# A two-layer encoder on one core: another order of transfers and products in the convolution, and products of the identity in TensorE's pauses

**Profile.** One profiled execution on the slowest core, in us unless ns is written; L12 is line 12 of the kernel. 1 busy time (PEld: TensorE's weight loads), 2 busy tenths in 40 slices (PEclk: granted clock), 3 DMA queues, 4 the chain that ended last, 5 costly groups with the idle time before them and its releaser, 6 DMA issues.

```text
span 1459.0 us, 18832 instructions
## 1 busy us (share of the span) xinstructions
PE 1378.7 (94%) x6882; PEld 703.8 (48%) x6882; DVE 541.6 (37%) x1205; ACT 279.9 (19%) x555; POOL 34.5 (2%) x45
## 2 busy tenths in 40 slices
PE   5988989999999999999959888999999999999996
PEld 2435445454544544445438644554454544545443
DVE  1357353233232332323346963433223232232323
ACT  1026321111111111111123441111111111111111
POOL 2011000000000000000010000000000000000000
PEclk8999999999999999999989988999999999999998
DMA  8969974999999999999982146689999999999991
GB/s 336 376 210 323 353 283 185 391 421 421 421 422 422 422 422 422 422 422 422 421 320 88 59 173 258 248 333 407 415 413 417 409 414 418 417 408 412 415 415 51
DMA packets 82329, 510.93 MB, mean 350 GB/s; under 512 B 16958, under 2 KB 19053, under 8 KB 23657
## 3 DMA queue, kind: packets, MB, share of 16 engines
q1 hardware_dynamic: 80441, 507.81, 85.8%
q10 hardware_dynamic: 1472, 2.24, 0.4%
q0 software_dynamic: 368, 0.25, 0.2%
HBM read 507.20 MB, written 3.06 MB: 350 GB/s over the span
## 4 chain that ended last, share of the span: by engine, by line
PE 77%; DVE 6%; DMA 2%; issue 1%; ACT 0%; SPq 0%; DVEq 0%; ACTq 0%
PE bank L1691 31%; PE bank L1732 16%; PE bank L1670 9%; PE bank L1562 9%; DVE W L1997 4%; PE bank L1594 2%; PE bank L2150 2%; PE bank L1712 2%; PE bank L1700 1%; DMA ring<-in_pw_w 1%; PE bank L1637 1%; DMA W<-in_sh_w_down 1%; PE bank L2080 1%; PE bank L1703 1%; PE bank L2094 0%
## 5 line engine op out<-in xcount | busy, mean ns | idle before, releaser
L1732 PE MATMUL bank<-ring,W 128*64 128x512 f32 x1056 | 241.1, 598 | 1.2 <-DVE W L1487 1.2
L1691 PE MATMUL bank<-ring,W 128*64 128x512 f32 x1088 | 239.4, 592 | 1.9 <-DVE W L1440 0.9
L1691 PE MATMUL bank<-ring,hT 128*64 128x512 f32 x1024 | 225.2, 592 | 0.0
L1499 DVE SCALAR_TENSOR_TENSOR split<-bank,W,split 128x512 fp32r<-128x512 f32 x132 | 99.0, 750 | 192.1 <-ACT split L1311 187.5
L1472 DVE TENSOR_TENSOR W<-W,bank 128x256 f32<-128x256 f32 x66 | 41.2, 624 | 337.1 <-ACT W L1300 337.1
L1562 PE MATMUL bank<-pick,split 128*128 128x256 f32 x1088 | 162.0, 292 | 0.0
L1691 PEld LDWEIGHTS bank<-ring,W 128*64 128x64 f32 x1088 | 79.5, 137 | 155.5 <-issue 155.5
L1691 PEld LDWEIGHTS bank<-ring,hT 128*64 128x64 f32 x1024 | 73.5, 137 | 146.2 <-issue 146.2
L1670 PE MATMUL bank<-split,pickT 128*128 128x512 f32 x528 | 140.6, 408 | 3.3 <-DVE split L1499 3.3
L1562 PEld LDWEIGHTS bank<-pick,split 128*128 128x128 f32 x1088 | 138.5, 191 | 1.0 <-issue 1.0
L1311 ACT ACTIVATE split<-bank,W 128x512 fp32r<-128x512 f32 x132 | 90.7, 687 | 251.2 <-PE bank L1732 251.2
(11 more groups left out here) (273 smaller groups left out, 1016.7 us busy)
## 6 DMA issues: line engine op xcount, KB each, us to landing
ring<-in_exp_w_gate SPq DMA_DIRECT2D x132, 1024.0 KB, 11.1
ring<-in_exp_w_up SPq DMA_DIRECT2D x132, 1024.0 KB, 13.2
ring<-in_exp_w_down SPq DMA_DIRECT2D x132, 1024.0 KB, 11.4
ring<-in_ada_w SPq DMA_DIRECT2D x40, 1024.0 KB, 6.7
W<-in_ada_w SPq DMA_DIRECT2D x8, 1024.0 KB, 16.4
ring<-in_pw_w SPq DMA_DIRECT2D x4, 2048.0 KB, 14.1
ring<-in_w_in SPq DMA_DIRECT2D x4, 1952.0 KB, 13.9
ring<-in_w_out SPq DMA_DIRECT2D x1, 4096.0 KB, 16.0
```

The costliest lines, as they stand in the source:

```text
L1499: dve.scalar_tensor_tensor(O_lo[:, cols], banks[6 + h][:, :], gslot[:, 0:1], O_hi[:, cols].bitcast(F32), ALU.mult, ALU.subtract).then_inc( ...
L1691: last = pe.matmul(banks[4][64 * b:64 * b + 64, :], xgT[v][:, k, c0:c0 + 64], gu(slot(2 * u + b), k), start=(k == 0), stop=(k == KC - 1))
L1732: last = pe.matmul(banks[6 + h][64 * b:64 * b + 64, :], UT[:, j, 64 * b:64 * b + 64], down(slot(2 * u + b), j, h), start=(j == 0), stop=(j ...
```

**Starting point.**

| what | value |
|---|---|
| time, median of 3 runs | 1458.91 us (1455.89 to 1460.62) |
| the profiled execution: its own time | 1461.08 us |
| the profiled execution: its span | 1459.0 us |
| mean granted TensorE clock | 0.973 of full |
| busy: TensorE, VectorE, ScalarE | 1378.7, 541.6, 279.9 us |
| share of the chain that ended last: TensorE, VectorE, transfers | 77%, 6%, 2% |
| moved from and to HBM | 507.20 and 3.06 MB, 350 GB/s |
| convolution: pw1_low asked for, first product starts | 752.17, 766.23 us |
| convolution: first gated chunk on VectorE, last tap's reader | 778.41, 852.05 us |

**Task.**

```python
def reference(x, c, ...):
    c_act = jax.nn.silu(c)
    for l in range(DEPTH):                                   # 2
        mod = (c_act @ ada_w[l] + ada_b[l])[:, None, :]      # [1024] @ [1024, 6144]
        sh1, sc1, g1, sh2, sc2, g2 = jnp.split(mod, 6, axis=-1)
        h = rms_norm(x, norm1_w[l]) * (1 + sc1) + sh1
        if l % 2 == 0:
            mix = attention_mixer(h, ...)                    # h @ w_in, two kinds of heads, @ w_out
        else:
            mix = conformer_conv(h, ...)
        x = x + g1 * mix
        h = rms_norm(x, norm2_w[l]) * (1 + sc2) + sh2
        x = x + g2 * moe_ffn(h, ...)                         # router, 64 experts, shared expert
    return x

def conformer_conv(h, pw1_w, pw1_b, dw_w, dw_b, ln_w, ln_b, pw2_w, pw2_b):
    a = h @ pw1_w + pw1_b                                    # 1024 -> 2048
    g = a[..., :D_MODEL] * jax.nn.sigmoid(a[..., D_MODEL:])
    y = lax.conv_general_dilated(g, dw_w[:, None, :], ...,   # width 31, each channel for itself
                                 feature_group_count=D_MODEL) + dw_b
    y = jax.nn.silu(layer_norm(y, ln_w, ln_b))
    return y @ pw2_w + pw2_b
```

**Patch.**

`keep_busy` issues products of the identity with itself into a bank that nothing reads at the time. They are put at eight places: three at the start of attention, two inside `turn_rows` between the two rows (ends of attention and of the convolution), one ahead of the turn after layer 0's experts, and two in the convolution. In the convolution, the transfer of `pw1_low` is asked for ahead of the small rows and `PW2` only once all of pw1 is there; ScalarE runs one sigmoid on a column ahead of the first gate; `units(0, 4)` and `depthwise(7)` come ahead of the mean's additions for chunks 6, 3 and 7; the router's and shared expert's weights of layer 1 are asked for ahead of the first pair of experts instead of behind it and the last addition to X; the temporary of the last step is in Y instead of Ysq.

```diff
@@ -225,8 +225,15 @@
             wait_norm(dve, s, "rstd", t + 1)
             dve.tensor_scalar(XN[:, t, :], X[:, t, :], rstd[:, t:t + 1], None, ALU.mult).then_inc(s["xn"][0], 1)
 
-        def turn_rows(pe, s, first_bank):
+        def keep_busy(pe, bank, n):
+
+            for _ in range(n):
+                pe.matmul(bank[:, P:2 * P], ident, ident, start=True, stop=True)
+
+        def turn_rows(pe, s, first_bank, between):
             for t in range(TT):
+                if t == 1:
+                    keep_busy(pe, banks[first_bank], between)
                 wait_norm(pe, s, "xn", t + 1)
                 for k in range(KC):
                     last = pe.transpose(banks[first_bank + k // 2][:, (k % 2) * T + t * P:(k % 2) * T + (t + 1) * P],
@@ -884,7 +891,11 @@
                     for k in range(KC):
                         last = pe.transpose(banks[5][:, 16 * k:16 * k + 16], norm_rows[:, k::KC], ident[0:16, 0:16])
                     last.then_inc(rows_turned, 1)
-                    multiply_units(pe, 3, KC, banks[7], c_rep0)
+                    multiply_units(pe, 3, 6, banks[7], c_rep0)
+                    keep_busy(pe, banks[4], 11)
+                    multiply_units(pe, 6, 7, banks[7], c_rep0)
+                    keep_busy(pe, banks[4], 3)
+                    multiply_units(pe, 7, KC, banks[7], c_rep0)
                     pe.wait_ge(row_copied, 1)
 
                     for k in range(KC):
@@ -892,6 +903,7 @@
                             last = pe.matmul(banks[6][64 * h:64 * h + 64, k:2 * KC:KC], row0[:, k::KC],
                                              ident[:, 32 * h:P:64], start=True, stop=True)
                     last.then_inc(picked, 1)
+                    keep_busy(pe, banks[4], 6)
 
                     def project(t, n, k0, k1):
                         c0, w = PROJ_COLS[n]
@@ -1069,7 +1081,7 @@
                                 last = pe.matmul(banks[2 * t + h][:, :], catT[:, k, t * P:(t + 1) * P],
                                                  WOUT[:, k, 512 * h:512 * h + 512], start=(k == 0), stop=(k == KC - 1))
                             last.then_inc(mix_done, 1)
-                    turn_rows(pe, nx, 4)
+                    turn_rows(pe, nx, 4, 12)
 
 
 
@@ -1764,7 +1776,8 @@
                         last.then_inc(mid_summed, 1)
                     if nx:
                         pe.wait_ge(gated, 4)
-                        turn_rows(pe, nx, 0)
+                        keep_busy(pe, banks[7], 14)
+                        turn_rows(pe, nx, 0, 0)
             mem.close()
 
 
@@ -1790,11 +1803,13 @@
         def load_conv_weights(sp, low):
             v = pw1_w[0].rearrange("(p k) n -> p k n", k=KC)
             if low:
+                sp.dma_start(pw1_low, v[:, PW1_HIGH:KC]).then_inc(pw1_in, 16)
                 sp.dma_start(conv_rows[0:2, :], pw1_b[0].rearrange("(s n) -> s n", s=2)).then_inc(cvec_in, 16)
                 sp.dma_start(conv_rows[2:2 + CONV_W, :], dw_w[0]).then_inc(cvec_in, 16)
                 for a, src in enumerate((dw_b, conv_ln_w, conv_ln_b)):
                     sp.dma_start(conv_rows[2 + CONV_W + a:3 + CONV_W + a, :], src).then_inc(cvec_in, 16)
-                sp.dma_start(pw1_low, v[:, PW1_HIGH:KC]).then_inc(pw1_in, 16)
+
+                sp.wait_ge(pw1_in, 64)
                 sp.dma_start(PW2, pw2_w[0].rearrange("(k p) n -> p k n", k=KC)).then_inc(pw2_in, 16)
             else:
                 for k in range(0, PW1_HIGH, 2):
@@ -1834,6 +1849,7 @@
             PE_CHUNKS = KC - VEC_CHUNKS
             GROUPS_OF_4 = 8
             shifted_act, shifted_dve = sem("shifted_act"), sem("shifted_dve")
+            table_set = sem("table_set")
             wS = carve(PE_CHUNKS * 32).rearrange("p (m j i) -> p m j i", m=PE_CHUNKS, j=GROUPS_OF_4)
             eye = carve(32)
             GS = copies.rearrange("p (b i t) -> p b i t", b=PE_CHUNKS, i=4)
@@ -1842,7 +1858,7 @@
 
             PW1_ORDER = [0, 1, 4, 2, 5, 3, 6, 7]
             PLACE = [PW1_ORDER.index(m) for m in range(KC)]
-            Y_ORDER = [0, 1, 4, 2, 5, 3, 6, 7]
+            Y_ORDER = [0, 1, 4, 2, 5, 6, 3, 7]
             UNIT_BUFS = 6
             unit_in = [sem(f"unit_in{i}") for i in range(UNIT_BUFS)]
             unit_used = sem("unit_used")
@@ -1869,9 +1885,12 @@
                         sp.dma_start(unit_buf(i), units[:, i]).then_inc(unit_in[i % UNIT_BUFS], 16)
                     sp.wait_ge(unit_used, KC)
                     sp.wait_ge(mod_in, 48)
+
+                    sp.wait_ge(act_ready, KC)
+                    sp.wait_ge(row_stored, 16 * 6)
+                    sp.wait_ge(x_added, 1)
+                    load_router(sp, 1)
                     load_first_pair(sp, 1, 1)
-                    sp.wait_ge(x_added, 2 * TT)
-                    load_router(sp, 1)
 
                 @block.gpsimd
                 def _(pool):
@@ -1922,6 +1941,8 @@
                         act.wait_ge(glu_ready, PLACE[m] + 1)
                         shifted(m, 0, 4)
 
+                    act.activation(sig[:, 1, 0:1], ident[:, 0:1], ACT.Sigmoid).then_inc(table_set, 1)
+                    act.wait_ge(table_set, 1)
                     act.wait_ge(pads_clear, 2)
                     gate(0)
                     gate(1)
@@ -2057,7 +2078,7 @@
                         for h in range(2):
                             cols = slice(512 * h, 512 * h + 512)
                             dve.wait_ge(pw2_done, 2 * t + h + 1)
-                            tmp = Ysq.rearrange("p m t -> p (m t)")[:, 512 * (2 * t + h):512 * (2 * t + h + 1)]
+                            tmp = Y.rearrange("p m t -> p (m t)")[:, 512 * (2 * t + h):512 * (2 * t + h + 1)]
                             own.link(dve.tensor_tensor(tmp, banks[4 + 2 * t + h][:, :], gate_bc[:, cols], ALU.mult))
                             dve.tensor_tensor(X[:, t, cols], X[:, t, cols], tmp, ALU.add).then_inc(x_added, 1)
                         row_mean(dve, nx, t)
@@ -2071,6 +2092,7 @@
                         last = pe.transpose(banks[7][:, k * CONV_ROWS:(k + 1) * CONV_ROWS],
                                             conv_rows[:, k * P:(k + 1) * P], ident[0:CONV_ROWS, 0:CONV_ROWS])
                     last.then_inc(rows_turned, 1)
+                    keep_busy(pe, banks[6], 3)
                     pe.wait_ge(pw1_in, 64)
                     def pw1(m):
                         for s in range(2):
@@ -2115,6 +2137,7 @@
                     depthwise(5)
                     pe.wait_ge(cvec_ready, 1)
                     pw1(7)
+                    keep_busy(pe, banks[1], 14)
                     depthwise(6)
 
                     pe.wait_ge(c_rep_ready, 2)
@@ -2130,18 +2153,19 @@
                                                  stop=(i == KC - 1))
                             last.then_inc(unit_used, 1)
 
-                    for m in Y_ORDER[:-2]:
+                    for m in Y_ORDER[:-3]:
                         add_to_mean(m)
+                    pe.wait_ge(glu_ready, PLACE[3] + 1)
+                    units(0, 4)
                     depthwise(7)
-                    for m in Y_ORDER[-2:]:
+                    for m in Y_ORDER[-3:]:
                         last = add_to_mean(m)
                     last.then_inc(mean_done, 1)
-                    units(0, 3)
                     for m in range(KC):
                         pe.wait_ge(csq_ready, 2 * m // KC + 1)
                         last = pe.matmul(banks[1][:, 0:T], ones, Ysq[:, m], start=(m == 0), stop=(m == KC - 1))
                     last.then_inc(var_done, 1)
-                    units(3, KC)
+                    units(4, KC)
                     pe.wait_ge(pw2_in, 16)
                     for t in range(TT):
                         for h in range(2):
@@ -2150,7 +2174,7 @@
                                 last = pe.matmul(banks[4 + 2 * t + h][:, :], S[:, k, t * P:(t + 1) * P],
                                                  PW2[:, k, 512 * h:512 * h + 512], start=(k == 0), stop=(k == KC - 1))
                             last.then_inc(pw2_done, 1)
-                    turn_rows(pe, nx, 0)
+                    turn_rows(pe, nx, 0, 12)
             mem.close()
 
         with phase("attention"):
```

**Predicted.** The change was taken to act only in pauses and serial stretches around the two expert stages, with VectorE's taps critical in the convolution. Terms of 20.6 us less 2.6 us gave 18 us, so 1441 us, range 1433 to 1451 us.

**Effect.** Change in run time: -0.71%.

| | before | after |
|---|---|---|
| time, median of 8 runs | 1458.61 us (1455.89 to 1460.62) | 1448.89 us (1442.50 to 1449.91) |
| span of the profiled execution | 1459.0 us | 1446.8 us |
| mean granted clock | 0.973 | 0.986 |

The ratio is 0.9929, with a 95% interval of 0.9912 to 0.9947: the change makes the kernel 9.7 us, or 0.7%, faster by the medians. The two profiled executions lie 12.2 us apart: the one of the kernel before took 1461.08 us, 2.5 us above its median, so the stretches of the two profiles add up to more than the 9.7 us.

The account below looks back on a forecast made before the run.

Parts of the forecast that it names:

- depthwise(7) ahead of the last tap: Convolution, behind VectorE's taps: depthwise(7), 5.88 us behind the last tap, would mostly run before it; counted as 4.5 us.
- two additions: Convolution, behind the taps: two additions and then all of depthwise(7), 5.88 us, were said to follow the last tap.
- The second router and the shared expert: Before the second experts: 3 us from shorter idle time and slow work at the router, 1.8 us from asking earlier for sh_w_down.
- Full clock at the first pw1 product and the sigmoid table loaded ahead: Convolution's start, ahead of VectorE's tap chain: about 3 us from full clock and 1.3 us from the table loaded ahead.
- `pw1_low` sooner: Convolution's start: the half of pw1 asked for first no longer shares the queues with PW2, about 1 us.
- The first projection: Start of attention, at clock 0.50 after a pause: inserted products shorten the idle time and win back 3 us.
- The first router: Ahead of the first experts: 3 us by analogy with the second router, as its turn has the same code.
- The expert loops keep TensorE busy at full clock and should keep their length: Both expert stages: loops unchanged in length, so what ends earlier before a loop comes off the end.
- 2.6 us that were set aside: Taken off the sum for inserted products that run late at the lower clock and delay the turn, and slack elsewhere.
- The strongest way to the other side: Clock falls between inserted products, delaying turns and first products 1 to 2 us each; convolution's gain lost; about 1463 us.

**Why the prediction came out as it did.**

The forecast was 1441 us, 18 us faster, in a range of 1433 to 1451 us. Measured were 1448.89 us, 9.7 us faster. The direction and the range held, half of the gain did not.

The main cause of the gain is the new order at two places. With the order behind the taps and the order of the router's loads both put back, and all inserted products kept, the kernel took 1453.64 us: only 3.1 us of the 9.7 us were left. With the new order and no inserted product it took 1450.47 us, 6.6 us faster than before. The inserted products are no bystanders: added alone to the kernel before they gave 5.0 us (interval 2.2 to 7.9 us). By the medians the two gains overlap, 6.6 and 5.0 us against 9.7 us, though their intervals leave that open.

- depthwise(7) ahead of the last tap, forecast as 4.5 us because it would mostly run before that tap: from the last tap to the second product 19.48 us became 15.02 us, a gain of 4.46 us. The size is right and the mechanism is not. TensorE was at the four units until 846.5 us, so depthwise(7) started only 0.97 us before the last tap ended, and 2.67 of its 3.64 us still follow it. Half of the gain, 2.24 us, is clock: behind the last tap, after a pause of 3.90 us, it ran at 0.50 and took 5.88 us; now it follows dense work and runs at 1.00. That is no gift of the inserted products, as it takes 3.64 us in the kernel without them too, and 5.40 to 6.08 us in the kernels that have them and the old order. The number came out by luck. In all four kernels with the new order centring, the subtraction of the mean, starts 4.2 to 4.9 us behind the last tap, in all four with the old one 8.0 to 8.6 us. (Of the "two additions" that the forecast has ahead of depthwise(7) there is one, in two passes.)
- The second router and the shared expert, forecast as 3 us of clock and 1.8 us of waiting: from the turn to the first routed expert it went from 36.24 to 31.32 us, 4.92 us. The size is right, but the two are no two separate terms. With the inserted products alone the clock was 1.00 at the router and the stretch still took 36.94 us, because TensorE then waited 2.3 us for router_b and 3.4 us for sh_w_down; the clock pays only once the loads are early. The new order alone gave 33.17 us, 3.07 us of the 4.92.
- Full clock at the first pw1 product and the sigmoid table loaded ahead, forecast as 3 + 1.3 us: 3.68 us (12.18 to 8.50 us), but at a price in front of it. The clock was 0.82 over the first 4 us of that product, and 0.50 with the products alone, where pauses of 1.75, 1.83 and 1.07 us were left ahead of it. The three inserted products ahead of pw1 take 1.44 us; from the end of the small rows' transposes to the first gated chunk the changed kernel takes 9.94 us and the kernel without inserted products 9.98 us. So they won nothing here. Without them the stretch from the first product to the gated chunk fell from 12.18 to 9.98 us: 1.3 us is the table, and the clock there also rose sooner after the start (some 4.3 us instead of 6.2 us, read from windows of 1 us), for which no run isolates a reason.
- `pw1_low` sooner, forecast as 1 us from no longer sharing the queues with PW2: this step failed. `pw1_low` landed 7.5 us after its request instead of 14.0 us, but what had held it was not PW2. With the small rows asked for first again and PW2 still held back it took 13.4 us, so PW2 was worth 0.6 us and the small rows 6 us, by one trace each. In the changed kernel the small rows come last and TensorE waited 5.29 us for them. From the end of the expert loop to the first pw1 product it took 17.51 us, 1.05 us more than before; 1.44 us of that are the three inserted products, and what the turn had gained ahead of it went into the wait. With the rows ahead again it was 18.73 us.
- The first projection, forecast as 3 us "of slow work back": this step failed, twice over. In the profiled execution the clock fell all the same (0.50 at 38.5 us, after pauses of 2.01, 0.70 and 0.86 us), and the first block of products took 41.05 us from its start to that of the next, where it took 41.19 us before. Where the clock did hold, with the products alone, the block took 38.75 us and the product that waits for VectorE (L952) started at the same 86.45 us, as VectorE stood waiting for a unit of `ada_w`. I had put the projection on the path because TensorE was busy there; the 4.4 us pause that follows in the kernel before says it is not. The 1.75 us by which attention ended earlier are no evidence: the kernel without any inserted product ended it 3.56 us earlier than before.
- The first router, forecast as 3 us by analogy: 1.11 us in the changed kernel (33.85 to 32.74 us), since the clock fell to a mean of 0.57 there; 2.4 us with the products alone, where it stayed at 1.00 (31.47 us).
- "The expert loops keep TensorE busy at full clock and should keep their length": this failed. The first down product behind the table of extra blocks took 5.35 us instead of 3.65 us in both layers, for the most part at a granted clock of 0.50, 1.70 us each; the loops as a whole grew by 0.97 and 1.71 us. That is 2.7 us that the sum of the gains lacks.

Read from the trace, the steps that missed are the projection (3 us), the first router (1.9 us), the transfers (2 us), the first pw1 product and its gate (0.6 us) and the loops (2.7 us); that is 10.2 us of the forecast 20.6 us, against 2.6 us that were set aside. What is left, 10.4 us, and the 1.75 us of attention make up the 12.2 us of the profiled pair; the medians show 9.7 us. Attention alone ended between 192.67 and 199.11 us in six kernels whose code is the same up to there, and that spread is not explained here.

The strongest way to the other side, that late inserted products push back what follows, did not happen at the turns: the 14 ahead of the turn behind layer 0's experts ended before the scaled rows were there (0.96 us of wait left), and those between the rows left 0.32 us. It did happen at the first pw1 product, by 1.44 us. The share of the mean's order alone and of the router's order alone is read from the traces; the times of the kernels with one of them put back, 1448.49 and 1449.68 us, do not tell them from the changed kernel.

The Trainium skill, "TensorE: Matmul & The Clock Gate", section "What's actually happening", says that the activity window is free-running, so that the point where the clock changes differs from run to run of one kernel. The traces, one execution of each kernel, fit that. The down product that ran at 0.50 in both layers of the changed kernel took its full-clock 3.65 us in both layers of five of the six experiments' kernels, whose loops are the same, and 5.35 us in layer 0 alone of the sixth. The first 4 us of the first projection ran at 1.00, 0.91 and 0.92 in three of the six kernels with the inserted products and at 0.50 in the other three. And the mean granted clock of the changed kernel's own eight runs lies between 0.985 and 0.989, with 0.989 in the two fastest.

**What to carry to other kernels.**

Before you count a faster stage as gain, look at what the next product waits for: clock won ahead of a wait for a transfer only lengthens that wait, and the transfer has to be moved first. Work behind the last link of a chain costs twice when TensorE idles ahead of it, as it then ran at the lower clock here; with other work up to it that stretch was 15.0 to 15.7 us in all four traces with the new order, and 19.0 to 19.7 us in the four with the old one. Inserted work that is to hold the clock gives it in some runs and not in others, and where nothing is waited for it stands in the way itself. When transfers stand behind one another, putting the large one first does not help if the small ones are waited for just the same; look at the share of the DMA engines while they are awaited.

**What the hardware showed.**

- The clock can fall in the midst of dense work. Between 937.5 and 940.8 us TensorE runs short products, most of them of 1 to 40 columns, with hardly a pause; at 941 us the granted clock is 0.50 and the following products of 512 columns start 0.85 us apart in pairs, until about 944 us, instead of 0.43 us. The same stretch of the kernel before stays at 1.00. The first down product in layer 1, changed kernel, then the kernel before:

```profile
940.76 5.35 PE L1744 MATMUL bank<-ring,W 128*64 128x512 f32 x16
```

```profile
954.67 3.65 PE L1732 MATMUL bank<-ring,W 128*64 128x512 f32 x16
```

- A small transfer can keep one DMA engine and let the other 15 idle. The small rows are 144 KB in five transfers of rows of 4 KB. Asked for right behind 2 MB that landed at 755.9 us, they were there only at 762.9 us, and from 755.0 to 756.5 us the DMA share is 0.06, one engine of 16, at 21 GB/s. Asked for ahead of the 2 MB, they put it off by 6 us: from 755 to 759 us the last part of the 2 MB moves at the same share of 0.06 and 25 GB/s. 124 of the 144 KB are one transfer of 31 rows, the filter taps; at 25 GB/s they take 5 us, an estimate, and so does a sixteenth of the 2 MB, so the taps are the likely holder. No run here spreads them over more engines. The other four are of 4 to 8 KB. The Trainium skill, "DMA: Bandwidth & Descriptors", section "Bandwidth", calls transfers under 64 KB dominated by their descriptors; no run here asks for those four without the taps.
